# A mixer with fewer products, a first weight slot in halves, twelve ring slots, and eight lent buffers from the contexts on

### Which function is being tuned?

```python
D_MODEL, SEQ, MEM_LEN, D_FF = 2048, 256, 256, 8192      # batch 1, one layer, float32

h = rmsnorm(x, norm_mix_pre)
aq, ak, av, bq, bk, bv, bg, zf, zb, cx, cy = split(h @ w_in)
oa = windowed_gqa(aq, ak, av, rel_bias, attn_sink)         # 8 heads of 128, 2 key heads
ob = gla_mixer(bq, bk, bv, bg, zf, zb, ...)                # 4 heads, keys of 64, values of 128, both directions
oc = rglru_mixer(cx, cy, conv_w, conv_b, lru_wa, ...)      # conv, gates of 4 blocks, both directions
x = x + rmsnorm(concat(oa, ob, oc) @ w_out, norm_mix_post)

h, memn = rmsnorm(x, norm_x_pre), rmsnorm(mem, norm_mem)
x = x + rmsnorm(cross_attention(h, memn, xq, xk, xv, xo), norm_x_post)      # 4 heads of 512

h = rmsnorm(x, norm_ff_pre)
x = x + rmsnorm(square(relu(h @ w_up)) @ w_down, norm_ff_post)
```

### What was edited?

- The transfers of `early` and of the first quarter of x are issued ahead of the branch that sends the odd cores away, instead of behind it. The first weight slot comes in two halves with a semaphore each, and TensorE starts on the first half. Eight matmuls on `ones` stand ahead of the first product.
- The four partial sums of squares of x are added on VectorE, and one matmul with `ones` sums them over the partitions, where there were four.
- GLA's queries alone are computed from the own tokens' rows, in two column groups over even and odd chunks whose halves are added when they are turned (`both`). The own tokens' keys are turned out of `k_tok`, and no longer computed a second time. This turn stands behind the first gates.
- The decays' buffer `ed` holds two heads at a time instead of four, and VectorE takes the first two before ScalarE writes the next two. The pairs' products go over `qp`. `o_n`, `o_rs`, `gate_b`, `cy`, `o_x`, `hid` and `yg` lie over areas that are dead by then. The GLA area shrinks from 12800 to 10880 columns.
- The ring has twelve slots instead of ten. From the second slot of xv on, the halves of `h_all` and the two slots' room of `tmp_T` are lent to the stream, from the tenth on the memory's room, and from the second slot of xo on the room of `ctx_T`: eight buffers beside the fourteen.

```diff
...
 UNIT = HALF * CPB
-RING = 10
+RING = 12
 EPS = 1e-6
...
 GATES_BUFFER, LRU_KEPT, LRU_LENT, H_LENT = RING, RING + 1, (RING + 2, RING + 3), (RING + 4, RING + 5)
-BUFFERS = RING + 6
-KEPT_FROM = {GATES_BUFFER: S_BV + 4, **{b: S_AQ + 4 for b in (LRU_KEPT, *LRU_LENT)}}
-KEPT_FROM.update({b: S_CB + 4 * (half + 1) for half, b in enumerate(H_LENT)})
-KEPT_TO = {b: FIRST["xq"] for b in (*LRU_LENT, *H_LENT)}
+TMP_LENT, CTX_LENT = (RING + 6, RING + 7), (RING + 8, RING + 9)
+BUFFERS = RING + 10
+SPANS = [(b, 0, len(SLOTS)) for b in range(RING)] + [(GATES_BUFFER, S_BV + 4, len(SLOTS)), (LRU_KEPT, S_AQ + 4, len(SLOTS))]
+SPANS += [(b, S_AQ + 4, FIRST["xq"]) for b in LRU_LENT] + [(b, S_CB + 4 * (half + 1), FIRST["xq"]) for half, b in enumerate(H_LENT)]
+SPANS += [(b, FIRST["xv"] + 1, len(SLOTS)) for b in (*H_LENT, *TMP_LENT)] + [(b, FIRST["xv"] + 9, len(SLOTS)) for b in LRU_LENT]
+SPANS += [(b, FIRST["xo"] + 1, len(SLOTS)) for b in CTX_LENT]
 
 def place_slots():
-    free = [(0, b) for b in range(RING)] + [(after, b) for b, after in KEPT_FROM.items()]
+    free = [(after, b, end) for b, after, end in SPANS]
     fills, places = [0] * BUFFERS, []
     for s in range(len(SLOTS)):
-        free = [(after, b) for after, b in free if s < KEPT_TO.get(b, len(SLOTS))]
-        after, b = min(free)
-        free.remove((after, b))
+        free = [f for f in free if s < f[2]]
+        after, b, end = min(free)
+        free.remove((after, b, end))
         fills[b] += 1
         places.append((b, fills[b], after))
-        free.append((s + 1, b))
+        free.append((s + 1, b, end))
     return places
...
 PLACES = place_slots()
-LAST_LENT_SLOT = max(s for s, (b, _, _) in enumerate(PLACES) if b in LRU_LENT)
+LAST_LENT_SLOT = max(s for s, (b, _, _) in enumerate(PLACES) if b in LRU_LENT and s < FIRST["xq"])
 
...
         h_all = sb("h_all", [P, KC, SEQ])
-        lru_area, gla_area = sb("lru_area", [P, 6192]), sb("gla_area", [P, 12800])
+        lru_area, gla_area = sb("lru_area", [P, 6192]), sb("gla_area", [P, 10880])
         stage = sb("stage", [P, 2, NB])
...
         v_tok = area.take(TT, B_HEADS * B_VAL)
-        ed = area.take(B_HEADS, ENTRIES, TOK)
+        ed = area.take(HALF, ENTRIES, TOK)
         qp, kp = area.take(B_HEADS, ENTRIES, TOK), area.take(B_HEADS, ENTRIES, TOK)
...
         at_own = area.take(B_HEADS, TOK)
-        at_lv = ed
+        at_lv = qp
         q_b, k_b, q_end = (area.take(B_HEADS, TOK) for _ in range(3))
-        o_sq, o_rs, o_n, gate_b, cy, h_f, h_b = (area.take(4, TOK) for _ in range(7))
-        q_a = la.rearrange("p t s n -> p (t s n)")[:, 0:A_HEADS * TOK].rearrange("p (h n) -> p h n", h=A_HEADS)
+        o_sq, h_f, h_b = (area.take(4, TOK) for _ in range(3))
+        o_n, o_rs = o_sq, k_b
+        q_a, gate_b, cy = (la.rearrange("p t s n -> p (t s n)")[:, at:at + n * TOK].rearrange("p (h n) -> p h n", h=n)
+                           for at, n in ((0, A_HEADS), (A_HEADS * TOK, 4), ((A_HEADS + 4) * TOK, 4)))
         k_a = k_tok
...
         x_p, x_pT = area.take(HALF, MEM), area.take(HALF, MT, P)
-        q_x, o_x = area.take(KC, TOK), area.take(KC, TOK)
+        q_x = area.take(KC, TOK)
         rs_row, diag = area.take(MEM), area.take(MT, P)
-        yg = area.take(HALF, NB)
-        hid = tmp_T.rearrange("p k a n -> p (k a n)")[:, 0:2 * UNIT * TOK].rearrange("p (a k n) -> p a k n", a=2, k=UNIT)
+        o_x = q_x
+        hid = q_x.rearrange("p k n -> p (k n)").rearrange("p (a k n) -> p a k n", a=2, k=UNIT)
+        yg = gla_area[:, 2 * KC * X_HEADS * TOK:2 * KC * X_HEADS * TOK + HALF * NB].rearrange("p (b n) -> p b n", b=HALF)
         mem_junk = ctx_T.rearrange("p k a n -> p (k a n)").rearrange("p (m d) -> p m d", m=MT)
...
         buffers += [lru_slots[:, b] for b in (2, 0, 1)] + [halves[:, b] for b in range(2)]
+        cross_slots = gla_area[:, 0:4 * KPS * NB].rearrange("p (b c n) -> p b c n", b=4, c=KPS)
+        buffers += [cross_slots[:, b] for b in range(4)]
 
...
         slots_used, early_landed, late_landed, gatew_landed = (sem(n) for n in ("slots_used", "early_landed", "late_landed", "gatew_landed"))
+        first_half = sem("first_half")
         x_landed = [sem(f"x_landed{i}") for i in range(4)]
...
             "bqk_mm", "bqk_staged", "bqk_turned", "bqk_ready", "bk_ready", "bv_ready"))
-        side_mm, side_ready, ktilde_ready, ed_mm, ed_ready, qp_ready = (sem(n) for n in (
-            "side_mm", "side_ready", "ktilde_ready", "ed_mm", "ed_ready", "qp_ready"))
+        side_mm, side_ready, ktilde_ready, ed_mm, ed_ready, ed_used, qp_ready = (sem(n) for n in (
+            "side_mm", "side_ready", "ktilde_ready", "ed_mm", "ed_ready", "ed_used", "qp_ready"))
         pair_mm, pair_ready, S_mm, S_ready, o_mm, o_squared, o_ssq, o_sd, ob_ready = (sem(n) for n in (
...
 
+        nc.sync.dma_start(early[:, :], t["early"]).then_inc(early_landed, 16)
+        nc.sync.dma_start(x_raw[:, 0:4, :].rearrange("p k n -> p (k n)"), t["x"][0]).then_inc(x_landed[0], 16)
         core = nc.partition_id()
+        ctx.callback(nc.sync.wait_ge, early_landed, 16)
+        ctx.callback(nc.sync.wait_ge, x_landed[0], 16)
         ctx.enter_context(nc.If(core % (CORES // WORKERS) == 0))
...
 
-            sp.dma_start(early[:, :], t["early"]).then_inc(early_landed, 16)
-            for i in range(4):
+            n = KPS * NB // 2
+            whole = slot(0).rearrange("p c n -> p (c n)")
+            sp.dma_start(whole[:, 0:n], t["w_in"][0][:, 0:n]).then_inc(first_half, 16)
+            sp.dma_start(whole[:, n:], t["w_in"][0][:, n:]).then_inc(landed[PLACES[0][0]], 16)
+            for i in range(1, 4):
                 sp.dma_start(x_raw[:, 4 * i:4 * i + 4, :].rearrange("p k n -> p (k n)"), t["x"][i]).then_inc(x_landed[i], 16)
...
             pe.wait_ge(consts_set, 3)
+            for i in range(8):
+                pe.matmul(ps[:, 0, 0:P], ones[:, :], ones[:, :], start=True, stop=True)
 
...
                 pe.wait_ge(xg_ready, i + 1)
-                arrive(S_CX + i)
                 for kc in range(4 * i, 4 * i + 4):
+                    if kc == 0:
+                        pe.wait_ge(first_half, 16)
+                    if kc == 2 or kc % 4 == 0 and i > 0:
+                        arrive(S_CX + i)
                     for g in range(C_BLKS):
...
 
-            def low_rank_and_sums(i):
+            def low_rank(i):
                 pe.wait_ge(wz_ready, 1)
...
                     mm.then_inc(z_mm, 1)
-                pe.wait_ge(x_summed, i + 1)
-                mm = pe.matmul(x_ssq_ps, ones[:, :], x_part[:, i, :], start=(i == 0), stop=(i == 3))
-                if i == 3:
-                    mm.then_inc(x_ssq, 1)
 
...
                 conv_input(i)
-                low_rank_and_sums(i)
-            low_rank_and_sums(3)
+                low_rank(i)
+            low_rank(3)
+            pe.wait_ge(x_summed, 1)
+            pe.matmul(x_ssq_ps, ones[:, :], x_part[:, 0, :], start=True, stop=True).then_inc(x_ssq, 1)
 
...
                 for kc in range(KPS * i, KPS * (i + 1)):
-                    for c in range(HALF):
-                        mm = pe.matmul(ps[c * TOK:(c + 1) * TOK, 0, 0:BQK], own_h(kc), weights(S_BQ, kc)[:, c * BQK:(c + 1) * BQK],
-                                       start=(kc == 0), stop=(kc == KC - 1), tile_position=(0, c * TOK))
+                    c = kc % HALF
+                    mm = pe.matmul(ps[c * TOK:(c + 1) * TOK, 0, 0:BQK], own_h(kc), weights(S_BQ, kc)[:, 0:BQK],
+                                   start=(kc < HALF), stop=(kc >= KC - HALF), tile_position=(0, c * TOK))
             mm.then_inc(bqk_mm, 1)
...
 
-            pe.wait_ge(bqk_staged, 1)
-            for hd in range(B_HEADS):
-                for half in range(2):
-                    mm = pe.matmul(bqk_ps[half * B_KEY:(half + 1) * B_KEY, hd].rearrange("p a n -> p (a n)"), stage[:, 0, hd * B_KEY:(hd + 1) * B_KEY],
-                                   ident, start=True, stop=True, tile_position=(0, half * B_KEY))
-            mm.then_inc(bqk_turned, 1)
             def gates(s, kind):
...
             gates(0, 1)
+            pe.wait_ge(bqk_staged, 1)
+            pe.wait_ge(bk_ready, 1)
+            for hd in range(B_HEADS):
+                for half in range(2):
+                    pe.matmul(bqk_ps[half * B_KEY:(half + 1) * B_KEY, hd, 0, :], stage[:, 0, hd * B_KEY:(hd + 1) * B_KEY], both_m[:, 0:TOK],
+                              start=True, stop=True, tile_position=(0, half * B_KEY))
+                    mm = pe.matmul(bqk_ps[half * B_KEY:(half + 1) * B_KEY, hd, 1, :], k_tok[OWN1:P, 1, hd * B_KEY:(hd + 1) * B_KEY], ident[OWN1:P, OWN1:P],
+                                   start=True, stop=True, tile_position=(OWN1, half * B_KEY))
+            mm.then_inc(bqk_turned, 1)
             pe.wait_ge(la_ready, 1)
...
             mm.then_inc(pair_mm, 1)
-            pe.wait_ge(bk_ready, 1)
             turn(U_AQ)
...
                 act.wait_ge(ed_mm, i + 1)
```

(26 more changed lines are left out.)

### What did one profiled run look like?

How to read it: one execution, slowest core, us unless ns; L and a number is a source line. 1 busy time by engine, 2 the same in 40 slices (tenths; PEclk the granted TensorE clock), 3 DMA queues, 4 the chain that set the end, 5 groups by cost and what they waited for, 6 DMA issues and landing times.

```text
span 712.7 us, 6493 instructions; the slowest of 8 cores (6.3 to 712.7 us)
## 1 busy us (share of the span) xinstructions
PE 618.2 (87%) x2846; PEld 267.3 (38%) x2846; DVE 108.3 (15%) x188; ACT 89.9 (13%) x151; POOL 5.5 (1%) x15
## 2 busy tenths in 40 slices
PE   3999999999998999999995978777878777787875
PEld 3867554784433335566321322221222122222221
DVE  4263735302102001211001100000000000000001
ACT  2022735002303211100001000000000000000000
POOL 0001000000000000000000000000000000000000
PEclk9999999999998999999996899999999999999999
DMA  8984536988999999959999999999999999999961
GB/s 326 421 362 156 196 118 254 420 331 334 422 423 419 422 422 420 422 229 371 415 407 412 381 423 422 421 423 420 422 421 422 420 422 421 422 422 421 423 279 43
DMA packets 36923, 262.36 MB, mean 368 GB/s; under 512 B 4120, under 2 KB 4128, under 8 KB 5664
## 3 DMA queue, kind: packets, MB, share of 16 engines
q1 hardware_dynamic: 35856, 257.23, 87.8%
q0 software_dynamic: 1040, 4.73, 1.8%
HBM read 261.41 MB, written 0.53 MB: 368 GB/s over the span
## 4 chain that ended last, share of the span: by engine, by line
PE 51%; DMA 46%; ACT 1%; issue 0%; DVE 0%; SPq 0%; DVEq 0%; ACTq 0%
DMA ring<-in_w_up 19%; DMA ring<-in_w_down 19%; PE ps L449 18%; PE ps L458 6%; PE ps L485 4%; PE ps L560 4%; DMA ring<-in_xo 4%; DMA gate_w<-in_w_up 3%; PE ps L731 2%; PE ps L714 2%; PE ps L623 2%; PE ps L538 2%; PE ps L625 2%; PE ps L471 1%; DMA ring<-in_w_in 1%; PE ps L553 1%
## 5 line engine op out<-in xcount | busy, mean ns | idle before, releaser
L449 PE MATMUL ps<-ring,h 128*64 128x512 f32 x536 | 129.7, 611 | 25.5 <-DMA ring<-in_w_up 25.5
L458 PE MATMUL ps<-ring,gla_area 128*64 128x512 f32 x432 | 106.0, 619 | 26.6 <-DMA ring<-in_w_down 17.5
L449 PEld LDWEIGHTS ps<-ring,h 128*64 128x64 f32 x536 | 34.9, 139 | 115.4 <-issue 61.4
L449 PE MATMUL ps<-ring,gla_area 128*64 128x512 f32 x312 | 72.0, 598 | 6.7 <-DMA ring<-in_w_down 5.3
L458 PEld LDWEIGHTS ps<-ring,gla_area 128*64 128x64 f32 x432 | 27.7, 139 | 100.0 <-DMA ring<-in_w_down 48.5
L1264 DVE TENSOR_SCALAR stage<-ps,stat 128x512 f32<-128x512 f32 x8 | 6.0, 751 | 268.3 <-PE ps L449 268.3
L994 ACT ACTIVATE gla_area<-ps 128x512 f32<-128x512 f32 x8 | 4.8, 597 | 280.0 <-PE ps L471 280.0
L449 PEld LDWEIGHTS ps<-ring,gla_area 128*64 128x64 f32 x312 | 20.7, 136 | 51.2 <-issue 35.9
L485 PE MATMUL ps<-h_all,ring 128*128 128x256 f32 x128 | 30.3, 397 | 10.8 <-DMA ring<-in_w_in 10.8
L485 PEld LDWEIGHTS ps<-h_all,ring 128*128 128x128 f32 x128 | 25.4, 200 | 15.1 <-issue 11.3
L560 PE MATMUL ps<-ring,h_all 128*128 128x512 f32 x64 | 28.0, 592 | 0.0
(11 more groups left out here) (239 smaller groups left out, 485.0 us busy)
## 6 DMA issues: line engine op xcount, KB each, us to landing
ring<-in_w_up SPq DMA_DIRECT2D x53, 1024.0 KB, 27.3
ring<-in_w_down SPq DMA_DIRECT2D x53, 1024.0 KB, 27.0
ring<-in_w_in SPq DMA_DIRECT2D x28, 1024.0 KB, 13.1
ring<-in_xq SPq DMA_DIRECT2D x14, 1024.0 KB, 11.6
ring<-in_xo SPq DMA_DIRECT2D x14, 1024.0 KB, 10.6
ring<-in_xk SPq DMA_DIRECT2D x13, 1024.0 KB, 15.6
ring<-in_xv SPq DMA_DIRECT2D x13, 1024.0 KB, 11.4
ring<-in_w_out SPq DMA_DIRECT2D x10, 1024.0 KB, 8.5
```

The lines of the kernel that those rows point to most:

```text
L449: mm = pe.matmul(ps[c * TOK:(c + 1) * TOK, bank, :], rows(kk), slot(s)[:, HALF * kk + c, :], start=start and kk == 0, stop=stop and kk == ...
L458: mm = pe.matmul(ps[c * TOK:(c + 1) * TOK, Y_BANK + b, :], rows, slot(s)[:, HALF * b + c, :], start=start, stop=stop, tile_position=(0, c ...
```

### How fast was the old version?

| | |
|---|---|
| device time, median of 3 runs | 711.62 us (701.72 to 713.05) |
| the profiled execution's own time | 714.46 us |
| its span (core 4, the slowest) | 712.7 us |
| spans of cores 0, 2, 6 | 699.7, 703.0, 698.3 us |
| PE busy | 618.2 us (87%) |
| HBM read | 261.41 MB, 368 GB/s over the span |
| mean granted clock, core 4 | 0.982 |

### Did it help?

Change in run time: -1.0%.

The changed kernel takes 702.62 us (median of 20 runs, 697.04 to 707.05) against 710.69 us before (20 runs, 701.72 to 717.3). The ratio is 0.9897, with a 95% interval of 0.9878 to 0.9916: faster by about 1.0%, or 7 to 8 us. The forecast was 697 us, a gain of 14.5 us, with a range of 687 to 706 us. The time lies inside the range; a gain of over 2%, which the forecast held likelier (0.55 against 0.42), did not come.

The account below looks back on a forecast made before the run. TensorE and the transfers bound the kernel in turn; the stream's position at its last full stop sets the end. TensorE's 8.5 us plus 5 us from two ring slots, with smaller waits about 14.5 us, gave 697 us, between 687 and 706.

Parts of the forecast that it names:

- the start and the mixer: TensorE's own gain from the first product through queries and keys, forecast at about 8.5 us together.
- The likeliest case: Whole kernel: 697 us, a gain of about 14.5 us; faster by over 2% was given 0.55.
- the start: First product and first 32 records: early issue, half slot and early matmuls, about 3.5 us together.
- the sums: Mixer: three sums of 0.70 us that overlap their neighbours are dropped, giving 1.6 us.
- queries and keys: Mixer: half of the 7.11 us product of queries and keys is saved, giving 3.5 us.
- the part on the two ring slots: Stream of transfers: two more ring slots put it 5 us further ahead at each full stop.
- early issue: Start: issuing transfers ahead of the branch, estimated at 1.5 us.
- The half slot: Start: TensorE begins on half of the first weight slot, estimated at 1.2 us.
- The early matmuls: Start: matmuls ahead of the first product, estimated at up to 1 us.
- The eight late buffers: Behind the last full stop, where transfers already bound the time: they add little.
- the way to the other side: Late VectorE near 100 us and one late DMA engine eat most of the gain: about 705 us, within 2%, chance 0.42.
- The rival of a late VectorE: At about 100 us the half-size decay buffer puts VectorE between ScalarE and TensorE; part of the 0.42 case within 2%.

### Why the forecast gain came out at half

**The main cause: the start and the mixer bring 2.5 to 3.3 us and not the forecast 8.5 us.** With these parts alone (ten ring slots, no late buffers) the kernel takes 707.1 us against 710.43 us, ratio 0.9965 (0.9937 to 0.9993). The likeliest case had put them at more than half of the 14.5 us, and so leaned to the wrong side of 2%; the measured gain is 1.0%. In the traces the missing part stands ahead of the values: TensorE starts them 3.6 us earlier than before (mean of the four cores, changed kernel) instead of 8.5. Of that the start gives 1.6 us where 3.5 was forecast, the sums 1.6 us as forecast, and queries and keys 0.4 us where 3.5 was forecast. That the time lies in the range of 687 to 706 us is owed to the part on the two ring slots, and to a range wide enough for the rest.

**The halved product of queries and keys was counted at 3.5 us and nets 0.4 us.** Its product did shrink, from 7.11 to 3.65 us. But the forecast left the new turn out: keys are now turned from another buffer, in matmuls of their own that alternate with those of the queries, and the turn takes 4.2 us where it took 1.1 (32 records 0.13 us apart, where 16 stood of which two at a time start together). In 10 of 16 profiled cores with the new turn (the changed kernel and three variants) the granted clock then falls between 66 and 78 us; in 8 cores with the old turn it never does there. The changed kernel's core 4, columns as us, busy of PE, PEld, DVE, ACT, POOL, granted clock, DMA share, GB/s:

```profile
66.00:70.00 4.00, 4.00 (x27) 2.98 (x25) 0.00 (x0) 3.99 (x11) 0.00 (x0) 1.00 1.02 424
70.00:73.00 3.00, 3.00 (x17) 1.92 (x17) 0.85 (x3) 2.97 (x7) 0.00 (x0) 0.79 0.96 399
73.00:76.00 3.00, 3.00 (x6) 1.39 (x5) 3.00 (x6) 2.52 (x5) 0.00 (x0) 0.64 0.10 38
```

The clock's part can come back: near 215 us it falls again in every kernel, and for half as long on both cores of the changed kernel that had the first fall. Core 0, without it, and core 4, with it:

```profile
210.00:225.00 15.00, 14.12 (x54) 5.35 (x56) 2.96 (x5) 3.98 (x6) 0.55 (x1) 0.77 1.01 419
210.00:225.00 15.00, 11.55 (x54) 4.88 (x50) 4.41 (x8) 4.22 (x9) 1.25 (x2) 0.89 1.01 420
```

Over all kernels this holds for 5 of the 10 cores with the first fall. So the turn costs by its length on every core, and by the clock for good only on some. With the product and the turn put back as before, the kernel takes 699.7 us (ratio 0.9863, 0.9826 to 0.99), no slower than with the change, and from the end of the first 32 records to the values it needs 53.5 us, against 53.0 to 53.3 with the change and 55.1 before.

**The start was counted at 3.5 us and gives 1.6 on the mean of the cores; its early issue brings nothing to the time.** With the transfers behind the branch and the early matmuls removed the kernel takes 702.56 us, with them 702.62. The early issue of two small transfers puts the first weights back from 3.2 us to 4.9 to 6.3 us. The half slot did roughly what was forecast: with it alone the first product starts 0.9 us earlier on average (forecast 1.2). The early matmuls work on half of the cores: the first 32 records take 7.1 to 7.5 us in 8 of the 16 profiled cores that have them, and 8.8 to 10.1 in the other 8; without them 8.8 to 9.7 in all. The time is that of the slowest of four cores, so half is of little use. The slow records show the lower clock level in their duration: 763 ns, where the others take 379. Without the early matmuls TensorE had stood idle until then. With them it had worked for 3.8 us and then idled for 0.4 to 2.2 us, and the length of this pause does not tell the fast cores (0.4 to 2.0) from the slow ones (0.6 to 2.2); what does stays open. The cores without early matmuls agree with the Trainium skill, "TensorE: Matmul & The Clock Gate", section "What's actually happening", by which an idle TensorE is throttled to 1.2 GHz and activity releases it: all eight begin with records of 763 ns.

**The three dropped sums were sized rightly.** TensorE shows one of 0.70 us where there were four, each 0.54 to 0.63 us from the next record's start. From the end of the first block to the start of the last one core 4 takes 17.60 us instead of 19.24: 1.6 us.

**Two ring slots were forecast at 5 us and bring 4.1 us:** 703.04 us (ratio 0.991, 0.9877 to 0.9942) against 707.1 us with ten slots (0.9965, 0.9937 to 0.9993), both without the late buffers. The mean span of the four cores over all executions says the same: 701.7 us before, 699.2 with ten slots, 694.3 with twelve. This step was right: the stream of transfers stands still when all buffers are full, and its position there is TensorE's plus the buffers. Less what TensorE itself gained by the contexts' end, the stream is 0.3 us ahead of the kernel before with ten slots and 5.3 us with twelve (at its 120th MB, mean of four cores).

**The eight late buffers were forecast to add little, and do: the ratio is 0.991 without them and 0.9897 with them, intervals overlapping.** But the reason was only half right: the stop near 310 us, behind which they open, was not the last one. There was a second, shorter one, near 337 us (342 on core 2), on every core before and, without the late buffers, with ten and with twelve ring slots as well. Core 4 before:

```profile
335.00:340.00 5.00, 5.00 (x26) 1.72 (x24) 0.04 (x1) 0.00 (x0) 0.00 (x0) 1.00 0.71 239
```

It is gone with them, and the stream, averaged over its 16 engines, is some 2.5 us further ahead. This does not become time. From the stream's 260th MB to the last sums, a core without a long end (17 us and more, told of further down) takes 9.7 to 11.1 us in the kernels without the late buffers (8 profiled cores, mean 10.3) and 11.7 to 14.0 us in those with them (8 cores, mean 12.9). So what the stream gains is given back at its end, and the mean span of the four cores is 694.6 us with the late buffers and 694.3 without. Two things were found. First, one DMA engine can be later than the others. In the kernel before, on cores 0, 2 and 6, a share of 0.06, what one engine in sixteen moves, goes on through the stop near 310 us while the others stand. Core 6:

```profile
308.00:313.00 5.00, 5.00 (x25) 3.65 (x25) 0.92 (x3) 0.00 (x0) 0.00 (x0) 1.00 0.06 26
```

On core 4 nothing moves in that stop:

```profile
309.00:314.00 5.00, 5.00 (x24) 3.05 (x24) 1.16 (x4) 0.60 (x2) 0.00 (x0) 1.00 0.00 0
```

A slot is usable when its last part has landed, so a stop taken away would give the fifteen engines more than it gives the late one. That this is why the 2.5 us are lost at the end was argued and not tested. The forecast had named it as the way to the other side; the loss is real, but smaller than the mixer's part. Nor is the late engine of 310 us shown to be the one that is late at the end, since the records do not name the engines. What they show speaks against it: on six of the 24 profiled cores the share falls to 0.00 in the stop near 310 us, and those six all have a long end of 17 to 23 us, with one engine alone at work for 7 us and more; of the other 18 only two have. The Trainium skill, "DMA: Bandwidth & Descriptors", section "Why a DMA increments its semaphore by 16 and not by 1", says that a transfer runs on up to 16 engines that finish independently and that only the full count means landed. The trace agrees in so far as TensorE waits about 0.5 us for each slot in such an end, while the share is 0.07.

Second, more buffers do not put more transfers in flight. From 400 us on, the time from issue to landing is 27 us and SyncE's issue itself takes 2.1 us, with 12, 14 or 22 buffers alike. Issues of the kernel before and of the changed one, from 400 to 650 us, shortest/median/longest ns:

```profile
L388 SPq DMA_DIRECT2D ring<-in_w_up x42: 327/2132/4168, 400.3 to 637.8; - x42
```

```profile
L404 SPq DMA_DIRECT2D ring<-in_w_up x23: 432/2122/6288, 409.9 to 626.2; - x23
L404 SPq DMA_DIRECT2D gla_area<-in_w_up x10: 433/2140/6306, 418.9 to 586.5; - x10
```

Near the start one issue takes 0.43 us. 27 us at 2.49 us a slot are, by this estimate, about 11 slots in flight. With 22 buffers the issue then does not wait for a buffer, and about half of them hold nothing; that it waits for room in the queue is the reading that is left.

**The rival of a late VectorE did not come true.** The forecast's way to the other side also had VectorE, between ScalarE and TensorE at the half-size decay buffer, hold TensorE up at about 100 us. The decays' second half starts without a gap on TensorE, and the lead of core 4 stays at 1.1 us from the decays to the sums behind w_out (88.6 to 87.5 us and 213.4 to 212.2 us).

Together, for the profiled executions: TensorE is 4.2 us earlier at the contexts' end (mean of four cores, forecast 8.5 and 1 us of smaller waits; between the values and there it gained 0.6 us), the stream 12.1 us earlier at its 260th MB, and the last sums 10.0 us. This pair of executions lies further apart than the medians: 714.46 and 703.25 us, against 710.69 and 702.62. Over all executions the mean span of the four cores falls by 7.1 us, from 701.7 (17 executions) to 694.6 us (20).

### What carries over to other kernels?

Where TensorE and a stream of loads bound the time in turn, find the last moment at which the stream stands still for want of a buffer; a second, shorter stop can stand behind the long one. Only what brings TensorE there earlier, or lets the stream stand further ahead there, counts (two more slots: 4.1 us of a possible 5). Cost the rearrangement that a saved product makes necessary, record by record: many small matmuls, of which no two start together, ate 3.1 of 3.5 us here. And before giving more buffers to a stream, look at how long an issue takes; where it is already 2 us instead of 0.4, further buffers stay empty.

### What did the runs show of the hardware?

- SyncE had about 11 transfers of 1 MB in flight, an estimate from 27 us and 2.49 us a slot: issue to landing was 27.0 to 27.3 us in the median for w_up and w_down into ring slots with 12, 14 and 22 buffers, and the issue took 2.1 us instead of 0.43.
- The end of the stream differs from core to core and from run to run by more than this change is worth. From the 260th MB to the last sums it takes 10 to 14 us on 16 of the 24 profiled cores and 17 to 23 us on 8: 23 us on core 4 before and after, 20 and 21 us on cores 0 and 6 with twelve slots and no late buffers. In such an end the DMA share is 0.07 for 10 us while TensorE waits for each slot (core 0 of that kernel):

```profile
670.00:680.00 10.00, 7.75 (x32) 2.03 (x32) 0.69 (x1) 0.69 (x2) 0.00 (x0) 1.00 0.85 355
680.00:690.00 10.00, 7.75 (x33) 2.03 (x33) 0.00 (x0) 0.00 (x0) 0.00 (x0) 1.00 0.07 29
```

  What makes one engine late was not found.
- Two transfers of 0.8 MB together, issued ahead of the branch on the core's number, go with a later start behind the branch: the first weights were issued at 4.9 to 6.3 us instead of 3.2, and ScalarE's first instruction came at 2.8 to 4.2 us instead of 2.3. What delays it was not measured.
- The windows give a granted clock of 1.00 for the first matmuls, although their records last 763 ns instead of 379; the records' durations tell it, not that column.
